# Background steps of three layers ordered by the count of TensorE's k steps

**Profile.** The page is one execution under the profiler, slowest core; times in us unless marked ns, Lnnn a source line. Parts: engine busy times, 40 slices in busy tenths (PEclk is TensorE's granted clock), DMA queues, the critical chain, the costliest instruction groups (busy, mean ns, idle before and its releaser), DMA issues.

```text
span 3250.6 us, 27490 instructions
## 1 busy us (share of the span) xinstructions
PE 2676.2 (82%) x9628; PEld 1562.8 (48%) x9628; DVE 1613.5 (50%) x3060; ACT 984.7 (30%) x1796; POOL 1449.0 (45%) x1256
## 2 busy tenths in 40 slices
PE   4887789798999899969999867777777777777778
PEld 2576678566556567746557642223222222222223
DVE  4565654322342242333222387786884488444442
ACT  3543422444455344533224311111111111111111
POOL 1342332232002223201013357777777777777774
PEclk8899999899999999978999989999999999999999
DMA  4322202222001122101012269999999999999997
GB/s 183 113 95 85 96 15 87 69 66 70 20 20 46 59 68 78 47 26 39 14 65 90 72 231 409 409 409 407 409 400 409 409 410 398 408 409 410 409 409 308
DMA packets 183766, 664.52 MB, mean 204 GB/s; under 512 B 20176, under 2 KB 21584, under 8 KB 183504
## 3 DMA queue, kind: packets, MB, share of 16 engines
q0 software_dynamic: 147456, 536.94, 41.5%
q1 hardware_dynamic: 36176, 125.84, 11.8%
HBM read 660.60 MB, written 2.10 MB: 204 GB/s over the span
## 4 chain that ended last, share of the span: by engine, by line
DMA 21%; PE 14%; POOL 8%; DVE 6%; issue 4%; ACT 1%; ACTq 0%; DVEq 0%; POOLq 0%
PE three_banks L923 8%; DMA late_rows<-in_down,p_misc 7%; PE two_banks L923 7%; DMA early_rows<-in_up,p_misc 5%; DMA early_rows<-in_down,p_misc 4%; POOL late_rows L2405 4%; POOL early_rows L2405 4%; DMA late_rows<-in_up,p_misc 4%; DVE late_rows L2333 2%; DVE early_rows L2333 1%; DVE p_scr L1745 1%; DVE p_misc L2299 0%; DMA raw<-in_w_tiles 0%; ACT m_ga L1309 0%; DVE p_misc L2240 0%
## 5 line engine op out<-in xcount | busy, mean ns | idle before, releaser
L2373 POOL TENSOR_TENSOR w_low<-raw,w_high 128x1024 fp32r<-128x1024 f32 (+1 forms) x156 | 379.1, 2432 | 1239.6 <-ACT w_high L1309 1239.5
L923 PE MATMUL three_banks<-late_rows,p_misc 128*128 128x512 f32 x1088 | 537.5, 621 | 162.5 <-DMA late_rows<-in_up,p_misc 124.9
L923 PE MATMUL three_banks<-early_rows,p_misc 128*128 128x512 f32 x960 | 471.3, 619 | 147.1 <-DMA early_rows<-in_up,p_misc 107.3
L923 PE MATMUL two_banks<-x_high,w_high 128*128 128x512 f32 x1168 | 515.0, 441 | 52.0 <-ACT g_dec L1309 17.9
L923 PE MATMUL two_banks<-x_low,w_high 128*128 128x512 f32 x1168 | 474.6, 406 | 0.0
L923 PE MATMUL two_banks<-x_high,w_low 128*128 128x512 f32 x1168 | 473.8, 406 | 0.0
L2333 DVE CUSTOM_DVE_ANT_0 late_rows<-late_rows,two_banks 128x1024 f32<-128x1024 f32 x272 | 329.6, 1218 | 225.7 <-DMA late_rows<-in_down,p_misc 225.6
L923 PEld LDWEIGHTS three_banks<-late_rows,p_misc 128*128 128x128 f32 x1088 | 189.2, 191 | 502.1 <-DMA late_rows<-in_up,p_misc 316.6
L2333 DVE CUSTOM_DVE_ANT_0 early_rows<-early_rows,two_banks 128x1024 f32<-128x1024 f32 x240 | 290.9, 1218 | 206.8 <-DMA early_rows<-in_down,p_misc 197.2
L1309 ACT ACTIVATE p_misc<-const,p_misc 128x128 f32<-128x128 f32 x512 | 190.4, 398 | 623.3 <-PE three_banks L923 593.3
L923 PEld LDWEIGHTS three_banks<-early_rows,p_misc 128*128 128x128 f32 x960 | 166.9, 191 | 436.8 <-DMA early_rows<-in_up,p_misc 276.8
(11 more groups left out here) (331 smaller groups left out, 3171.2 us busy)
## 6 DMA issues: line engine op xcount, KB each, us to landing
raw<-in_w_tiles SPq DMA_DIRECT2D x162, 512.0 KB, 3.5
raw<-in_w_ada_T SPq DMA_DIRECT2D x48, 512.0 KB, 4.3
late_rows<-in_down,p_misc POOLq DMA_INDIRECT x272, 14.6
late_rows<-in_up,p_misc POOLq DMA_INDIRECT x272, 15.0
early_rows<-in_down,p_misc POOLq DMA_INDIRECT x240, 14.3
early_rows<-in_up,p_misc POOLq DMA_INDIRECT x240, 14.8
xT<-in_xT SPq DMA_DIRECT2D x1, 2048.0 KB, 10.9
g_q<-in_w_ada_T SPq DMA_DIRECT2D x1, 2048.0 KB, 16.2
```

What stands on the lines that cost most here:

```text
L923: return e.matmul(o, l, r, start=start, stop=stop)
L2373: e.tensor_tensor(low, raw_tile(slot, n), high.bitcast(F32), ALU.subtract).then_inc(*pool.done(("weights", m), ("raw_free", slot, use)))
```

**Old kernel.**

| what | value |
|---|---|
| time, median of 3 runs | 3254.98 us (3253.64 to 3255.85) |
| profiled execution, its own time | 3252.36 us |
| its span | 3250.6 us |
| TensorE matmul busy | 2676.2 us, 82% |
| VectorE busy | 1613.5 us, 50% |
| ScalarE busy | 984.7 us, 30% |
| GpSimd busy | 1449.0 us, 45% |
| mean granted TensorE clock | 0.957 |

**Computes.**

```python
def gated_delta(q, k, v, g, beta):      # 8 heads of 128, in chunks
    decay = where(tril, exp(g[:, None] - g[None, :]), 0)
    L = where(strict, (k * beta) @ k.T * decay, 0)
    u, w = triangular_solve(L + eye, [v * beta, k * beta * exp(g)])
    attn = where(tril, q @ k.T * decay, 0)
    ...                                  # then the recurrence over chunks

def sliding_window_attention(q, k, v, sinks):   # 16 heads of 64, window 128
    s = where(band, q @ k.T * scale, -inf)
    m = maximum(max(s), sink)
    p = exp(s - m)
    return (p / (sum(p) + exp(sink - m))) @ v

def mlstm(q, k, v, i, f):                # 8 heads
    b = cumsum(log_sigmoid(f))
    w_intra = exp(where(causal, b[:, None] - b[None, :] + i, -inf) - m_t)
    qk = (q @ k.T) * w_intra
    num = qk @ v + w_inter * (q @ C.T)
    h = num / maximum(abs(sum(qk) + w_inter * (q @ n)), exp(-m_t))
    ...                                  # C, n, m carried to the next chunk
```

**Modification.** More kinds of step get an entry in `WORK`, so that the order's clock counts their matmuls too. In the delta rule `pace[0]` becomes 1, and silu, the chunk's steps and the modulation's dot products are held by `until`; where the projections wait for earlier heads, the order calls `alone`, which counts an empty round as one. Local attention runs at a pace of 2, with its head norms and softmax steps held. In mLSTM the turning of the gate rows to columns becomes a step of its own, `ml_columns`, in the background 14 counts later; the first steps of a head take the three banks of their lane in turn instead of one; and the pace is 2.

```diff
...
@@ -104,7 +104,11 @@
 
 
 
-    WORK = {"stick_logits": 3, "stick_sums": 7.5, "stick_values": 3, "head_square": 1.5}
+    WORK = {"chunk_square": 2.5, "chunk_turn": 3.5, "chunk_decay": 1.6, "chunk_kk": 1.3, "chunk_qk": 3, "chunk_first": 1.7,
+            "level_a": 1.3, "level_b": 2.6, "chunk_uw": 2.6, "stick_logits": 3, "stick_sums": 7.5, "stick_values": 3,
+            "head_square": 1.5, "rope": 1.3, "turn": 1.7, "soft": 2.5, "soft_turn": 3.5, "soft_values": 2.6,
+            "ml_decay": 1.6, "ml_qk": 1.3, "ml_inter": 1.6, "ml_kw": 1.7, "ml_floor": 1.6, "ml_state": 2,
+            "ml_square": 1.3}
 
     def __init__(self):
         self.items, self.running = [], []
@@ -241,6 +245,7 @@
             while all(busy):
                 yield
             slot, use = load("ada_load", tile)
+            yield from o.until(o.clock + (0 if late else 6))
             yield
             o.add("ada_dot", tile, slot, use, late)
             busy[slot] = False
@@ -279,15 +284,9 @@
         o.add("delta_gates_d", o.bank(4, 6))
 
     def silu(name, h):
-        o.add("silu_a", name, h)
-        yield
-        o.add("silu_b", name, h)
-        yield
-        o.add("silu_c", name, h)
-        yield
-        o.add("silu_d", name, h)
-        yield
-        o.add("silu_e", name, h)
+        for step in ("silu_a", "silu_b", "silu_c", "silu_d", "silu_e"):
+            o.add(step, name, h)
+            yield from o.until(o.clock + 3)
         seen.add((name, h))
 
     def chunk(h, lane):
@@ -296,9 +295,10 @@
         mine = lambda: o.bank(3 * lane, 3 * lane + 3)
         b, b2 = mine(), mine()
         o.add("chunk_square", h, lane, b, b2)
+        sent = o.clock
         yield
         o.add("chunk_norm", h, lane, b, b2)
-        yield
+        yield from o.until(sent + 6)
         o.add("chunk_turn", h, lane, mine(), mine())
         yield
         decay = mine()
@@ -310,31 +310,37 @@
         qk, beta = mine(), mine()
         o.add("chunk_qk", h, lane, kk, qk, beta)
         seen.add(("keys", h))
+        sent = o.clock
         yield
         o.add("chunk_lower", h, lane, qk, beta)
-        yield
+        yield from o.until(sent + 5)
         o.add("chunk_first", h, lane, mine())
-        yield
+        yield from o.until(o.clock + 2.5)
         for level in range(1, LEVELS):
             b = mine()
             o.add("level_a", h, lane, level, b)
-            yield
+            yield from o.until(o.clock + 1.5)
             x, xt = (mine() if level < LEVELS - 1 else None), mine()
             o.add("level_b", h, lane, level, b, x, xt)
+            sent = o.clock
             yield
             o.add("level_c", h, lane, level, x, xt)
-            yield
+            yield from o.until(sent + 2)
         o.add("chunk_uw", h, lane, mine(), mine())
 
+    pace[0] = 1
     o.background(delta_gates(), *(in_turn(chunk, range(n, H, 2), n) for n in range(2)), modulation(16, 56, False))
     for pair in range(0, H, 2):
         while pair >= 4 and not (("keys", pair - 4) in seen and ("keys", pair - 3) in seen):
-            o.tick()
+            o.alone()
         for name in "qkv":
             def convolved(i, bank, name=name, pair=pair):
                 o.add("conv", name, pair + i, bank)
                 o.background(silu(name, pair + i))
             linear(2 * P, "h1", convolved)
+    o.drain()
+    pace[0] = 4
+    o.add("settle", "delta")
     o.drain()
     o.add("settle", "delta")
 
@@ -497,6 +504,7 @@
             o.background(post(i))
         return evac
 
+    pace[0] = 2
     linear(D, "h3", rotated("at_q"))
     linear(P, "h3", rotated("at_k"))
     linear(P, "h3", token_major("at_v"))
@@ -509,13 +517,16 @@
 
     def windowed():
         softmax(0)
-        yield
+        ready = o.clock + 11
         for n, (j, gp) in enumerate(items):
+            yield
+            after = ready
             if n + 1 < len(items):
                 softmax(n + 1)
-            yield
+                ready = max(o.clock + 11, after + 7)
+            yield from o.until(after)
             o.add("soft_turn", n, j, gp, [o.bank(2, 4) for _ in range(2 if j else 1)])
-            yield
+            yield from o.until(o.clock + 2)
             b = o.bank(4, 6)
             o.add("soft_values", n, j, gp, b)
             yield
@@ -540,14 +551,20 @@
     o.add("settle", "mlstm")
     gate_banks = o.that_bank(4), o.that_bank(5)
     o.add("ml_gates", weights(), *gate_banks)
-    o.add("ml_rows", *gate_banks, o.bank(4, 6), o.bank(4, 6))
-    o.add("settle", "mlstm2")
+    o.add("ml_rows", *gate_banks)
+
+    def columns():
+        yield from o.until(o.clock + 14)
+        o.add("ml_columns", o.bank(4, 6), o.bank(4, 6))
+        o.add("settle", "mlstm2")
+        seen.add("columns")
 
     def mlstm(h, lane):
-        mine = lambda: o.that_bank(3 * lane)
-        b = mine()
-        o.add("ml_decay", h, lane, b)
-        yield
+        while "columns" not in seen:
+            yield
+        mine = lambda: o.bank(3 * lane, 3 * lane + 3)
+        o.add("ml_decay", h, lane, mine())
+        yield from o.until(o.clock + 2)
         o.add("ml_qk", h, lane, mine())
         yield
         o.add("ml_inter", h, lane, mine())
@@ -555,23 +572,25 @@
         o.add("ml_kw", h, lane, mine())
         yield
         o.add("ml_floor", h, lane, mine())
+        yield from o.until(o.clock + 2)
         num, den = o.that_bank(3 * lane + 1), o.that_bank(3 * lane + 2)
         for j in range(TB):
-            o.add("ml_state", h, lane, j, num, den, mine() if j < TB - 1 else None)
-            if j < TB - 1:
-                yield
+            last = j == TB - 1
+            o.add("ml_state", h, lane, j, num, den, None if last else o.that_bank(3 * lane))
+            if not last:
+                yield from o.until(o.clock + 1)
         o.add("ml_den", h, lane, den)
+        sent = o.clock
         yield
         o.add("ml_inverse", h, lane)
-        yield
-        b = mine()
+        yield from o.until(sent + 7)
+        b = o.that_bank(3 * lane)
         o.add("ml_square", h, lane, num, b)
         yield
         o.add("ml_norm", h, lane, b)
         yield
 
-    pace[0] = 3
-    o.background(*(in_turn(mlstm, range(n, H, 2), n) for n in range(2)))
+    o.background(columns(), *(in_turn(mlstm, range(n, H, 2), n) for n in range(2)))
     linear(D, "h3", sigmoid_of("ga"))
     linear(D, "att", lambda i, bank: o.add("mix_att", i, bank))
     linear(D, "h3", sigmoid_of("gm"))
@@ -1198,7 +1217,7 @@
-            def ml_rows(gate_i, gate_f, bank, bank2):
+            def ml_columns(bank, bank2):
                 own(bank)
                 e.wait_ge(*at["ri_row"])
...
```

More of the change, by code:

```diff
@@ L1299, in tensor_program @@
                 stick_logits=stick_logits, stick_sums=stick_sums, stick_values=stick_values, rope=rope, soft=soft,
-                soft_turn=soft_turn, soft_values=soft_values, ml_gates=ml_gates, ml_rows=ml_rows, ml_decay=ml_decay,
+                soft_turn=soft_turn, soft_values=soft_values, ml_gates=ml_gates, ml_columns=ml_columns, ml_decay=ml_decay,
                 ml_qk=ml_qk, ml_inter=ml_inter, ml_kw=ml_kw, ml_floor=ml_floor, ml_state=ml_state,
@@ L1615, in sigmoid_b, with ml_rows @@
                 f(o, o, ACT.Exp).then_inc(*act.done(("sigmoid", what, i)))
-            def ml_rows(gate_i, gate_f, bank, bank2):
+            def ml_rows(gate_i, gate_f):
                 e.wait_ge(*at["i_in"])
@@ L2352, in vector_program @@
                 sb_gate=sb_gate, sb_split=sb_split, rope_tables=rope_tables, norm_3=norm_3, rope_add=rope_add,
-                soft=soft, soft_out=soft_out, sigmoid_a=sigmoid_a, ml_rows=ml_rows, ml_decay=ml_decay, ml_qk=ml_qk,
+                soft=soft, soft_out=soft_out, sigmoid_a=sigmoid_a, ml_rows=ml_rows, ml_columns=ml_columns, ml_decay=ml_decay, ml_qk=ml_qk,
                 ml_inter=ml_inter, ml_kw=ml_kw, ml_state=ml_state, ml_den=ml_den, ml_square=ml_square,
```

**Effect.** The edit cost 1.9% of the run time.

The changed kernel takes 3316.9 us (median of 4 runs, 3313.6 to 3318.7) against 3255.4 us before: a ratio of 1.0188, 95% interval 1.0171 to 1.0206. It is 61 us slower, where 75 us less was forecast.

A forecast was written before the change was run, and what follows sets the result against it. TensorE, working longest, was taken to lose at most some 205 us to idling and lower clock before about 1650 us; roughly a third returns: 35 (delta rule), 15 (local attention), 25 (mLSTM), together 75 us, giving 3180 us, between 3140 and 3225.

The forecast's parts named there:

- at most 205 us stand behind that: Ahead of about 1650 us: TensorE's idle time and time lost to a lower granted clock, some 205 us at most.
- More projection work stands inside each round trip: Delta rule: one k step instead of four between rounds, and held steps, put more projection work inside ScalarE-TensorE round trips.
- 15 us less was forecast: Local attention: 15 us back, with projections put in front of matmuls' waits for ScalarE on aux.
- 35 us back in the delta rule: Delta rule: 35 us of TensorE's idle and clock loss regained, the last two heads still draining with nothing beside them.
- a way to the slower side, 3275 us: Chunks' heads wait longer for inputs and the delta rule's tail grows more than gaps shrink: about 3275 us; slower 0.06.
- 25 were put down for it: mLSTM with its gate rows: 25 us back, most of it the 21 us gap at 1400 us.

**Why the prediction was wrong.**

The forecast was 3180 us; the changed kernel took 3316.9 us against 3255.4. The main cause lies in local attention's softmax: the finer order left two k steps where eight had stood between the next item's scores and this item's product with the values, while ScalarE's queue holds the copy that the product needs behind work on those new scores. With the turn of an item's weights put ahead of the next item's scores, and nothing else altered, the changed kernel took 3242.0 us, 75 us less and 0.4% faster than the kernel before. In the changed kernel this stretch is 42.5 us longer than before; the delta rule's, the second loss, is 41.2 us longer.

**What bounds the softmax was read rightly.** The prediction said that TensorE idles in short round trips with ScalarE and VectorE and then runs at a lower granted clock, and that at most 205 us stand behind that. The softmax with the turn put first shows such a gain: its stretch fell from 226.1 us before the change to 192.6 us, with TensorE busy for all of it at a granted clock of 0.99 in place of 0.95.

**"More projection work stands inside each round trip" failed in the softmax.** It was concluded from the finer pace without counting the k steps between dependent steps. The pace of 4 had put eight k steps between the next item's scores and the product with the values, with an item every 16; the change puts two there, with an item every 8. The copy of the turned weights, which the product needs, stands in ScalarE's queue behind the next item's exponents. TensorE therefore waited 4.0 us in most items, 53.1 us in 14 waits. Before it waited 10.8 us in the ten waits beside projections, and 17.2 us more in the last four items, for which no projection was left. After most of the new gaps the matmuls ran at the lower granted clock (in ten of the last twelve items the product with the values took 2.7 to 2.85 us, where 1.55 was usual before). The stretch grew from 226.1 to 268.7 us, where 15 us less was forecast. Two runs show it from two sides. With the hold behind the turn at 6 counts in place of 2 the kernel took 3265.8 us; with the hold left at 2 and the turn ahead of the next scores it took 3242.0 us, and in that stretch TensorE no longer waited for ScalarE at all. The Trainium skill, PSUM — Partial Sum Buffer, section "Engine vs sequencer instructions", says that ScalarE's, VectorE's and GpSimd's queues are strictly first in, first out. The trace agrees: ScalarE stood idle until 1350.06 us with the turn done at 1347.9, and made the copy at 1352.13, after the exponents.

**"35 us back in the delta rule" was wrong in sign: it ends 41.2 us later.** The prediction counted the waits of the chunks and not the modulation, whose 40 tiles share two load buffers with the weights and share VectorE with the chunks. With a hold of 6 counts a tile, eight of its dot products stood behind the last projection, most of them a wait of 3.6 us for the load and 1.2 us for the product in series; the last two heads wait for them, and TensorE was busy for 6.3 of the 45.3 us after 446 us. The old order left 11 behind its last projection, but there chunk steps of heads 2 to 5 stood between them and TensorE was busy for 47.8 of 63.5 us; the finer order had moved those chunk steps in among the projections. Shortening the hold only moves the cost. With 3 counts the tail was gone, VectorE waited 59.7 us for loads in place of 21.3, and the kernel took 3326.7 us; with no hold it took 3383.5 us. With the 40 loads and dot products left out the delta rule ended 47.4 us earlier in the changed kernel and 27.5 us earlier in the one before. By that difference 19.9 of the 41.2 us go to the modulation, and 21.3 us are left to the finer order itself.

**Those 21.3 us are seen but not undone one by one.** Without the modulation TensorE is idle for 78.1 us up to the end of the stage with the new order and for 64.0 with the old, and its matmuls take 448.6 us against 441.4, at a clock of 0.91 against 0.95. Without the modulation the new order ends its projections 99 us later (430.0 us against 330.7) and what follows them takes 78 us less: the chunks were moved in among the projections as intended, and lengthened that part by more than the part behind it shrank. Two pieces can be seen in the trace. The old order had every input of the last heads ready long before they were needed, while in the new one the silu of the last value tiles stands in the open, with a wait of TensorE of 10.1 us (11.3 with the modulation). And among the projections TensorE waits three times 3.8 us at a chunk's step, by the profile for ScalarE's silu of the keys, where the old order has no such wait. No run undid either, so how much of the 21.3 us each makes is not shown; nor was it tried which of the new holds makes the rest. The prediction named a way to the slower side, 3275 us: the projections are spread, the heads wait for their inputs, and the part with no projection beside it grows. The first half came, the projections end at 446.6 us in place of 356.5; the second did not, the part behind them shrank from 226.4 to 177.5 us. The softmax's wait was not thought of.

**mLSTM went the way that was forecast, for less.** Its stretch, from the gates to the projection behind the mix, fell from 301.6 to 287.2 us: 14 us, where 25 were put down for it. Most of these 25 were taken from the 21 us in which TensorE is idle between 1400 and 1450 us in the old order, and that gap was misread: 17.9 of the 21 us lie before the gates' first matmul at 1435.6 us, in the softmax's last four items, and only 3.1 us behind the gates. Between the gates' last matmul and the turn of their rows TensorE used to wait 9.6 us; now projections run there. After that it still waits 5.7 us, once, for a small tile of VectorE's. The kernel before and the changed one, both without the modulation's loads and dot products in the delta rule, show 309.5 and 287.1 us for the same stretch, so the old stretch differs by 8 us between two kernels that are alike in it, and the gain is 14 to 22 us.

The sum by stages: 41.2 (delta rule), then 2.1 back, 42.5 (softmax), 14.3 back (mLSTM), 3.1 back to the end make the 64.2 us between the two profiled spans; the medians differ by 61.5 us.

**What to carry to other kernels.**

When an order is made finer, count for each dependent step how many k steps now stand between what it needs and itself; a finer pace without longer holds takes distance away. In a queue that keeps its order, put the short copy that another engine is waiting for ahead of work that itself waits for something just issued. And before moving work out of a stage's tail, list what else must be through by the stage's end and was covered by that work, here 40 loads through two buffers: with a hold of 6 counts the last eight stood alone behind the projections, and with 3 or none VectorE waited for their loads while the projections still ran (59.7 and 120.8 us in place of 21.3).

**What the runs showed of the hardware that was not expected.**

Some of VectorE's operations with two inputs in SBUF became much slower in the new order, without more work. Groups of the delta rule up to 624 us, before and after (count, busy us, mean ns, idle before):

```profile
L1753 DVE SCALAR_TENSOR_TENSOR g_u<-g_keys,g_u 128x512 f32<-128x512 f32 x8 | 7.7, 958 | 0.0
L1753 DVE SCALAR_TENSOR_TENSOR g_dec<-g_v,g_dec 128x512 f32<-128x512 f32 x8 | 6.5, 819 | 0.0
```

```profile
L1772 DVE SCALAR_TENSOR_TENSOR g_dec<-g_v,g_dec 128x512 f32<-128x512 f32 x8 | 18.3, 2290 | 6.1 <-ACT g_dec L1328 6.0
L1772 DVE SCALAR_TENSOR_TENSOR g_u<-g_keys,g_u 128x512 f32<-128x512 f32 x8 | 17.9, 2236 | 0.4
```

One of the slow ones, and GpSimd at that time, in the kernel after:

```profile
426.47 2.34 DVE L1772 SCALAR_TENSOR_TENSOR g_u<-g_keys,g_u 128x512 f32<-128x512 f32 x1
```

```profile
425.90 2.36 POOL L2394 TENSOR_TENSOR w_low<-raw,w_high 128x1024 fp32r<-128x1024 f32 x1 [4.38 <-ACT w_high L1328]
```

It runs beside GpSimd's split of a weight tile (425.90 to 428.26 us), and takes 2.34 us where the same form took 0.68 at 455.89 us (for g_dec), between two operations of GpSimd. The Trainium skill, SBUF — State Buffer, section "SBUF: two separate sides", says that such an operation of VectorE and one of GpSimd that reads SBUF exclude each other for their whole length, since they share a pair of ports; the trace agrees with that. Of the 16 operations in these two groups after the change, 15 begin while an operation of GpSimd runs, and each of the 15 ends 0.55 us after that operation does; the sixteenth took 0.68 us. Before, two of the 16 did so (2.87 and 1.75 us), and the other 14 took 0.68 or 0.69 us. So the new spacing of silu's steps puts them beside the weight splits and other work of GpSimd again and again. VectorE spends 36.2 us in them in place of 14.2; no run moved them apart, so what this costs the stage is open.
